# Low parts of the own-token stage's weights on VectorE alone, in a two-block transformer kernel on eight cores

### Which function is being tuned?

```python
def second_block(x, mem, ...):
    h = rmsnorm_2(x, g_mix)
    c_b, c_c, c_x, q, k, v, q_m, g1, g2, g3 = split(h @ w_in)
    y_conv = c_b * causal_dwconv3(c_c * c_x, conv_w, conv_b)
    y_moba = moba_attention(rmsnorm_2(q), rmsnorm_2(k), v)
    y_mem = memory_cross_attention(q_m, mem_n, w_mem_kv, ...)
    merged = (sigmoid(g1 + bg1) * (y_conv @ w_br_conv)
              + sigmoid(g2 + bg2) * (y_moba @ w_br_moba)
              + sigmoid(g3 + bg3) * (y_mem @ w_br_mem))
    x = x + merged @ w_o
    a, b = split(rmsnorm_2(x, g_ffn) @ w_up)        # 1024 -> 2 x 2816
    a = causal_dwconv3(a, ffn_conv_w, ffn_conv_b)   # three taps along the tokens
    return x + (silu(a) * b) @ w_down               # 2816 -> 1024
```

### What was edited?

In the own-token stage VectorE now makes half 0 and then half 1 of every unit, at the place where it made half 1. GpSimd's loop ends with unit 27. `wait_lo` counts two of VectorE's increments for each unit. Nothing else differs.

```diff
             if u < OU:
                 eng.wait_ge(lo_ready, 2 * u + half + 1)
-            elif half == 0:
-                eng.wait_ge(lo_ready, OU + u + 1)
             else:
-                eng.wait_ge(lo_dve_ready, u - OU + 1)
+                eng.wait_ge(lo_dve_ready, 2 * (u - OU) + half + 1)
...
                 def lows(u):
 
-                    for half in (range(2) if u < OU else (0,)):
+                    for half in range(2):
                         low(nc.gpsimd, pool, u, half).then_inc(lo_ready, 1)
...
-                for u in range(2, NU):
+                for u in range(2, OU):
...
                     evacuate(b)
                     for u in (pl.split_at.get(b["u"], []) if b["unit_first"] else []):
                         if OU <= u < NU:
-                            low(V, dve, u, 1).then_inc(lo_dve_ready, 1)
+                            for half in range(2):
+                                low(V, dve, u, half).then_inc(lo_dve_ready, 1)
```

### What did one profiled run look like?

How to read it: one execution, slowest core, us unless ns; L and a number is a source line. 1 busy time by engine, 2 the same in 40 slices (tenths; PEclk the granted TensorE clock), 3 DMA queues, 4 the chain that set the end, 5 groups by cost and what they waited for, 6 DMA issues and landing times.

```text
span 891.1 us, 10061 instructions; the slowest of 8 cores (877.2 to 891.1 us)
## 1 busy us (share of the span) xinstructions
PE 755.4 (85%) x3525; PEld 569.9 (64%) x3525; DVE 557.0 (63%) x915; ACT 388.5 (44%) x623; POOL 358.4 (40%) x151
## 2 busy tenths in 40 slices
PE   0386889888998999999999978998689987866785
PEld 0365779667776777787788866884445654544563
DVE  1888940675535645555342463429965697899996
ACT  3540110433333344532047563437465655765552
POOL 0363411442202210222035685339542574567772
PEclk9898765787898999999889999887778887868777
DMA  8993910111011101111036345375647798567830
GB/s 233 342 304 108 284 47 1 47 48 49 4 44 48 47 3 48 48 48 48 1 103 229 131 159 188 109 240 174 234 149 243 245 321 295 190 229 252 278 137 12
DMA packets 27233, 127.41 MB, mean 143 GB/s; under 512 B 3472, under 2 KB 8080, under 8 KB 16176
## 3 DMA queue, kind: packets, MB, share of 16 engines
q1 hardware_dynamic: 19808, 113.46, 38.2%
q10 hardware_dynamic: 7088, 13.03, 4.8%
q0 software_dynamic: 288, 0.28, 0.1%
HBM read 123.36 MB, written 2.36 MB: 141 GB/s over the span
## 4 chain that ended last, share of the span: by engine, by line
PE 58%; DVE 23%; issue 7%; ACT 5%; DMA 4%; POOL 2%; SPq 1%; ACTq 0%; DVEq 0%; POOLq 0%
PE pj L1155 32%; PE po L1402 5%; DVE arena L1959 4%; PE sc L1212 3%; DMA arena<-in_ada_t 3%; DVE arena L1799 3%; PE pt L1359 2%; PE sc L1243 2%; DVE a_lo L857 2%; ACT a_hi L1448 2%; DVE w_lo L857 1%; PE sc L1246 1%; DVE arena L1965 1%; PE po L1386 1%; PE pt L1307 1%
## 5 line engine op out<-in xcount | busy, mean ns | idle before, releaser
L857 POOL TENSOR_TENSOR w_lo<-raw,w_hi 128x1024 fp32r<-128x1024 f32 x69 | 176.3, 2566 | 402.6 <-ACT w_hi L1448 402.4
L1155 PE MATMUL pj<-w_hi,a_hi 128*128 128x512 f32 (+2 forms) x492 | 217.8, 443 | 32.6 <-DVE w_lo L857 14.9
L1155 PE MATMUL pj<-w_hi,a_lo 128*128 128x512 f32 (+2 forms) x492 | 206.2, 419 | 0.0
L1155 PE MATMUL pj<-w_lo,a_hi 128*128 128x512 f32 (+2 forms) x492 | 206.1, 419 | 0.0
L1155 PEld LDWEIGHTS pj<-w_hi,a_hi 128*128 128x128 f32 (+1 forms) x492 | 99.3, 202 | 56.5 <-DVE w_lo L857 16.5
L1155 PEld LDWEIGHTS pj<-w_hi,a_lo 128*128 128x128 f32 (+1 forms) x492 | 99.2, 202 | 26.7 <-issue 2.0
L1448 ACT ACTIVATE w_hi<-raw 128x1024 fp32r<-128x1024 f32 x82 | 83.8, 1052 | 65.5 <-PE pj L1155 62.1
L1155 PEld LDWEIGHTS pj<-w_lo,a_hi 128*128 128x128 f32 (+1 forms) x492 | 99.7, 203 | 19.5 <-issue 1.2
L857 POOL TENSOR_TENSOR a_lo<-arena,a_hi 128x1024 fp32r<-128x1024 f32 x28 | 77.0, 2752 | 48.2 <-ACT a_hi L1448 48.1
L1501 ACT ACTIVATE arena<-sc,nmax 128x512 f32<-128x512 f32 (+5 forms) x76 | 40.7, 538 | 109.1 <-PE pt L1359 51.4
L1982 DVE TENSOR_REDUCE nmax<-sc 128x1 f32<-128x512 f32 (+5 forms) x76 | 36.2, 504 | 64.1 <-PE sc L1252 56.0
(11 more groups left out here) (276 smaller groups left out, 1228.5 us busy)
## 6 DMA issues: line engine op xcount, KB each, us to landing
raw<-in_weights SPq DMA_DIRECT2D x48, 1024.0 KB, 5.5
arena<-in_weights SPq DMA_DIRECT2D x45, 1024.0 KB, 7.8
arena<-in_ada_t SPq DMA_DIRECT2D x12, 1024.0 KB, 10.7
arena<-in_x SPq DMA_DIRECT2D x1, 2048.0 KB, 14.0
arena<-in_cmp_w_k ACTq DMA_DIRECT2D x1, 2048.0 KB, 10.8
arena<-in_cmp_w_v ACTq DMA_DIRECT2D x1, 2048.0 KB, 18.7
arena<-in_x ACTq DMA_DIRECT2D x1, 2048.0 KB, 11.3
x_rows<-arena ACTq DMA_DIRECT2D x4, 512.0 KB, 4.0
```

Source lines behind the costliest of these rows:

```text
L857: return V.tensor_tensor(lo[:, z].rearrange("p k n -> p (k n)"), raw_ring[pl.raw_slot[u]][:, half], hi[:, z].rearrange("p k n -> p (k n)") ...
L1155: mm = pe.matmul(dst, st[x], mv[y], start=b["first"] and i == 0 and z == 0, stop=b["last"] and i == last and z == 2)
```

### What were the times without the change?

| | |
|---|---|
| Timed runs | 888.73, 898.25, 926.15 us (median 898.25) |
| Profiled execution, span of the slowest core | 891.1 us (cores: 877.2 to 891.1) |
| PE, busy in the span | 755.4 us (85%) |
| DVE | 557.0 us (63%) |
| ACT | 388.5 us (44%) |
| POOL | 358.4 us (40%) |
| DMA | 127.41 MB, mean 143 GB/s |

### What was expected?

The prediction took VectorE, slowed by waits for GpSimd, to bound the own-token stage outside attention, where PE is full. Its terms, -32.2 us, took 891.1 to 858.9; half of 7.15 added for the runs' level gave 862 us, range 847 to 882.

### What happened to the run time?

The edit saved 4.8% of the run time.

The changed kernel takes 852.59 us (median of 4 runs, 840.53 to 856.4) against 893.49 us for the kernel before (median of 4, 887.26 to 926.15). In some executions, whatever the kernel, the cores of one die show a lower clock and take longer; ratios, and the differences between kernels in the experiments, leave such executions out. The ratio is 0.952, with a 95% interval of 0.946 to 0.958: 4.8% faster. Timed again later, beside other kernels, it gave 841.39 against 890.36, a ratio of 0.948 (0.941 to 0.954). The forecast was 862 us, a gain of 36; the gain was 43 to 47. The direction and the mechanism held, and the sum of the terms was too small.

What follows compares the result with a forecast made beforehand.

Steps and rivals of the forecast that it cites:

- The direction: Whole kernel: faster, below 880.3 us, with a chance of 0.80.
- the mechanism: Own-token stage: VectorE and GpSimd block each other; with GpSimd empty, VectorE gets back 102 us against 79 us added.
- the sum of the terms: Gains by stretch, own panels to tail: -7.5 + 1 - 6 - 5 - 11.7 - 3 = -32.2 us.

### What carries over to other kernels?

Before an elementwise job is shared between VectorE and GpSimd, look for one form that has two durations in the trace, and set them beside the other engine's work in order of time: if the long one ends a clean duration after the other engine's instruction, the two take turns. Then compare rates, not loads: here a unit took 3.34 us with two engines and 2.27 with one. Price instructions that follow each other by the distance of their starts, and count all forms of the engine that read two operands or move float32 in bulk, not only the ones that are moved: here those others gave back 47.7 us, and without them the change would have added 14.9 us of work to DVE.

### What did the runs show of the hardware that was not expected?

- A GpSimd memset of 128x816 (782 ns) left VectorE's two-operand subtractions at 1220 ns, although 51 of 65 memsets ran beside one. A GpSimd subtraction of that size (2463 ns in the mean) made them 1734 to 1891.
- Two engines that both show as busy without a gap took turns: 3.34 us a unit, about the sum of 2.3 and 1.1.
- A load of 136 KB took 16.93 us while the weights' queue held the DMA engines full: from 694.6 to 711.7 us their share was 1.00, at 311 GB/s. It is issued from another queue. The Trainium skill (DMA: Bandwidth & Descriptors, section Queues, rings and completion order, Arbitration) says that an engine takes turns between its queues, a packet at a time. With 72 packets from this load's queue between 690 and 715 us, against 1174 of the weights', one might have expected it sooner; the runs do not show why it took as long as it did.
- Record lengths of VectorE overlap: 1.22 us each, 1.14 from start to start. Busy time in a stretch counts the second, and a sum over records the first.
